# Key norms of thirteen turns moved from the delta rule to the projection stage

## What was changed

The 16 key tiles of token tiles 0 to 3 are squared on ScalarE in the projection stage as soon as they are mixed, summed over heads by fp32 products into one PSUM bank (32 rows for each turn, four turns side by side), and the roots of all 13 turns are taken at once. The state-space stage clamps and inverts them on VectorE, into a buffer that the delta rule reads. There the five steps are left out of the first 13 turns; `kinv` stays, with four products of 32 rows by 128 instead of eight of 64 by 64. The order strings are not touched.

```diff
@@ -113,6 +113,8 @@
+KEY_ROWS = 2 * GC
+NKEYS = LAST_AT // TB
 RW_COLS = ("w0", "a0", "k_k", "k_a", "r_k", "lnx_g", "lnx_b")
...
@@ -171,6 +173,8 @@
+        self.norms = self.x0[:, 0:(NKEYS // 4 + 2) * TB]
+        self.pick = self.x0[:, (NKEYS // 4 + 2) * TB:(NKEYS // 4 + 3) * TB].rearrange("p (j c) -> p j c", c=KEY_ROWS)
...
@@ -182,6 +186,24 @@
+        self.norms_ready = e.sem("norms_ready")
+
+    def norm_of(self, s, width):
+
+        at_ = s % 4 * KEY_ROWS
+        return self.norms[at_:at_ + KEY_ROWS, s // 4 * TB:s // 4 * TB + width]
+
+
+def whole_keys(u):
+
+    flat = u[:].rearrange("p k t -> p (k t)")
+    pick = flat[:, 0:HP * KEY_ROWS].rearrange("p (j c) -> p j c", c=KEY_ROWS)
+    return pick, flat[:, 2 * NOUT * L:2 * NOUT * L + 4 * TB]
+
+
+def key_blocks(x):
+
+    return [x[0:P, 0:NKEYS // 4 * TB], x[0:NKEYS % 4 * KEY_ROWS, NKEYS // 4 * TB:(NKEYS // 4 + 1) * TB]]
...
@@ -448,6 +470,9 @@
+        key_out, key_mm = e.sem("key_out"), e.sem("key_mm")
+        pick, key_norms = whole_keys(u)
+        kk = poles.before_CA[:, KD * TW:(KD + 3) * TW].rearrange("p (i t) -> p i t", t=TW)
+        KEYS = [i for i, t in enumerate(TILES) if KU + KR <= t[2] < KU + 2 * KR and t[3] < NT - 1]
...
@@ -622,6 +649,7 @@
+                sp.dma_start(pick, ins["masks"][:, MASKS_W + 2 * HP * P:MASKS_W + 2 * HP * P + HP * KEY_ROWS].rearrange("p (j c) -> p j c", c=KEY_ROWS)).then_inc(poles.par_in, 16)
                 for to, name in poles.loads():
...
@@ -680,6 +708,7 @@
                 pool.wait_ge(ssum_ready, NT)
+                pool.wait_ge(key_mm, len(KEYS))
                 step("CA")
                 pool.sem_inc(poles.CA_ready, 1)
...
@@ -740,6 +769,23 @@
+                def squared_keys(i):
+
+                    if i not in KEYS:
+                        return
+                    n, j = KEYS.index(i), TILES[i][2] - KU - KR
+                    act.wait_ge(poles.par_in, 16 * poles.LOADS)
+                    act.wait_ge(z_ready, z_count(i) + 1)
+                    if n >= 3:
+                        act.wait_ge(key_mm, n - 2)
+                    act.activation(kk[:, n % 3], zo[:, place(i), :], ACT.Square, scale=home.col["k_k"][:, j:j + 1]).then_inc(key_out, 1)
+
+                def key_roots():
+
+                    act.wait_ge(key_mm, len(KEYS))
+                    for to, x in zip(key_blocks(key_norms), key_blocks(fills[0])):
+                        act.activation(to, x, ACT.Sqrt).then_inc(key_out, 1)
...
@@ -804,7 +850,10 @@
                     for _ in PASSES[p][0]:
                         own_share(i)
+                        squared_keys(i - 2)
                         i += 1
+                    if b == PASS3 - 2:
+                        key_roots()
...
@@ -963,8 +1012,25 @@
+                def key_sums(i):
+
+                    if i not in KEYS:
+                        return
+                    n, (_, _, m, x) = KEYS.index(i), TILES[i]
+                    pe.wait_ge(poles.par_in, 16 * poles.LOADS)
+                    pe.wait_ge(key_out, n + 1)
+                    at_ = x * TW
+                    while at_ < (x + 1) * TW:
+                        s, end = at_ // TB, min((at_ // TB + 1) * TB, (x + 1) * TW)
+                        to = fills[0][s % 4 * KEY_ROWS:(s % 4 + 1) * KEY_ROWS, at_ - s * TB + s // 4 * TB:end - s * TB + s // 4 * TB]
+                        last = pe.matmul(to, pick[:, m - KU - KR], kk[:, n % 3, at_ - x * TW:end - x * TW], start=(n == 0 and s < 4), stop=(n == len(KEYS) - 1))
+                        at_ = end
+                    last.then_inc(key_mm, 1)
+
                 def fill(n):
 
+                    if n == 0:
+                        pe.wait_ge(key_out, len(KEYS) + 2)
                     if n >= 2:
                         pe.wait_ge(drive.fill_out, n - 1)
...
@@ -1019,6 +1085,7 @@
                             fill(FILLS_AT[b][k])
+                    key_sums(i - 4)
                     if i in (3, 4):
...
@@ -1455,7 +1522,8 @@
-STATE_ONLY = ["AqbT", "AqkT", "Yv", "Y", "rT", "rk", "sg", "bonus", "sx", "bb", "g"]
+KEY_NORM = ["kk2", "ss", "nrm", "nmax", "inv"]
+STATE_ONLY = KEY_NORM + ["AqbT", "AqkT", "Yv", "Y", "rT", "rk", "sg", "bonus", "sx", "bb", "g"]
...
@@ -1846,10 +1919,10 @@
                     elif step == "nmax":
                         after("act", "nrm", s)
-                        dve.tensor_scalar(n8[:, 0:W], n8[:, 0:W], L2_EPS, None, ALU.max).then_inc(prep_dve, 1)
+                        dve.tensor_scalar(home.norm_of(s, W), home.norm_of(s, W), L2_EPS, None, ALU.max).then_inc(prep_dve, 1)
                     elif step == "inv":
                         after("dve", "nmax", s)
-                        dve.reciprocal(n8[:, 0:W], n8[:, 0:W]).then_inc(prep_dve, 1)
+                        dve.reciprocal(home.norm_of(s, W), home.norm_of(s, W)).then_inc(prep_dve, 1)
...
@@ -2001,8 +2074,7 @@
                     elif step == "nrm":
                         after("pe", "ss", s)
-                        after("pe", "kinv", s - 1)
-                        act.activation(n8[:, 0:W], sum_k[:, 0:W], ACT.Sqrt).then_inc(prep_act, 1)
+                        act.activation(home.norm_of(s, W), sum_k(s), ACT.Sqrt).then_inc(prep_act, 1)
...
@@ -2129,15 +2201,17 @@
                         after("act", "kk2", s)
                         wait_side_free("ss", s)
                         for j in range(HP):
-                            for h in HALF:
-                                last = pe.matmul(sum_k[h, 0:W], every4[h, j, h], v3(B["kk2"], W)[h, j], start=(j == 0), stop=(j == HP - 1))
+                            last = pe.matmul(sum_k(s), pick[:, j], v3(B["kk2"], W)[:, j], start=(j == 0), stop=(j == HP - 1))
                         last.then_inc(prep_pe, 1)
                     elif step == "kinv":
-                        after("dve", "inv", s)
+                        if is_full(s):
+                            after("dve", "inv", s)
+                        else:
+                            until(home.norms_ready, 4)
                         wait_side_free("kinv", s)
+                        rows = slice(s % 4 * KEY_ROWS, (s % 4 + 1) * KEY_ROWS)
                         for j in range(HP):
-                            for h in HALF:
-                                last = pe.matmul(v3(side[1], W)[h, j], spread_k[h, j, h], n8[h, 0:W], start=True, stop=True)
+                            last = pe.matmul(v3(side[1], W)[:, j], spread_k[rows, j], home.norm_of(s, W), start=True, stop=True)
                         last.then_inc(prep_pe, 1)
...
@@ -2324,6 +2398,10 @@
+    row = np.arange(P)[None, None]
+    ms += [(row % KEY_ROWS == GC * head[:, None] + j).reshape(P, -1)]
+    row = row[:, :, 0:KEY_ROWS]
+    ms += [((row // GC == head[:, None]) & (row % HP == j)).reshape(P, -1)]
...
@@ -2371,7 +2449,8 @@
-                sp.dma_start(row4, ins["masks"][:, MASKS_W:MASKS_W + HP * P].rearrange("p (j c) -> p j c", c=P)).then_inc(row_in, 16)
+                for i, to in enumerate((row4, row_k)):
+                    sp.dma_start(to, ins["masks"][:, MASKS_W + i * HP * P:MASKS_W + (i + 1) * HP * P].rearrange("p (j c) -> p j c", c=P)).then_inc(row_in, 16)
...
@@ -2417,10 +2496,10 @@
-                act.wait_ge(row_in, 16)
-                for to, n in ((row_k, "k_k"), (row_g, "lnx_g")):
+                act.wait_ge(row_in, 32)
+                for to, of, n in ((row_k, row_k, "k_k"), (row_g, row4, "lnx_g")):
                     for j in range(HP):
-                        last_ = act.activation(to[:, j], row4[:, j], ACT.Copy, scale=home.col[n][:, j:j + 1])
+                        last_ = act.activation(to[:, j], of[:, j], ACT.Copy, scale=home.col[n][:, j:j + 1])
                     last_.then_inc(rows_ready, 1)
...
@@ -2435,12 +2514,14 @@
                 gelu(3)
+                act.wait_ge(home.norms_ready, 2)
                 channels(2)
...
+                act.copy(home.pick.rearrange("p j (h i) -> p j h i", i=GC), home.every4.rearrange("p j (h c) -> p j h c", c=HD)[:, :, :, 0:GC])
...
@@ -2504,6 +2585,11 @@
                 link(dve.tensor_copy(HS[:, :, :, 0:SB], last[:, :, :, NOWN:]))
                 moved_on(HS[:, :, :, 0:SB], h0[:, :, :, 0:SB], [a[:] for a in few])
                 dve.sem_inc(end_ready, 1)
+                for to, x in zip(key_blocks(home.norms), key_blocks(whole_keys(u)[1])):
+                    dve.tensor_scalar(to, x, L2_EPS, None, ALU.max).then_inc(home.norms_ready, 1)
+                dve.wait_ge(home.norms_ready, 2)
+                for x in key_blocks(home.norms):
+                    dve.reciprocal(x, x).then_inc(home.norms_ready, 1)
                 for m in range(KU):
                     dve.wait_ge(g_sig, m + 1)
                     dve.tensor_tensor(mine[:, m], mine[:, m], sg[:, m], ALU.mult).then_inc(g_out, 1)
```

More of the change, by code:

```diff
@@ L148, in __init__ @@
         self.R_ready, self.CA_ready = e.sem("R_ready"), e.sem("CA_ready")
-    LOADS = 9 + 7
+    LOADS = 9 + 7 + 1
     def loads(self):
@@ L407, in pole_parameters, with project_in @@
```

(15 more changed lines are left out.)

## What the kernel has to compute

```python
z = zr + (prev - zr) * shift_mu                      # projected rows, mixed with the row before
r, k, v = z[..., :c1], z[..., c1:c2], z[..., c2:c3]
...
kk = (k * k_k).reshape(hs)                           # 8 heads of 64
kk = kk / jnp.maximum(jnp.sqrt(jnp.sum(kk * kk, axis=-1, keepdims=True)), L2_EPS)
...
def step(S, inp):
    r_t, w_t, k_t, v_t, kk_t, a_t = inp
    sa = jnp.einsum('bhvk,bhk->bhv', S, -kk_t)
    S = (S * w_t[:, :, None, :] + sa[..., None] * (kk_t * a_t)[:, :, None, :]
         + v_t[..., None] * k_t[:, :, None, :])
    return S, jnp.einsum('bhvk,bhk->bhv', S, r_t)
```

## Where the time went without the edit

| | before |
|---|---|
| median of 3 runs | 1106.94 us (1104.31 to 1152.69) |
| the profiled execution | 1114.46 us |
| its span on the slowest core (core 2) | 1112.7 us |
| spans of the 8 cores | 1096.4 to 1112.7 us |
| PE, DVE, ACT, POOL busy | 992.8, 775.3, 537.9, 376.9 us |
| mean granted clock, cores 0 to 3 and 4 to 7 | 0.940 and 0.964 |

### Profiler output for the unedited kernel

One profiled execution on the slowest core, in us unless ns is written; L12 is line 12 of the kernel. 1 busy time (PEld: TensorE's weight loads), 2 busy tenths in 40 slices (PEclk: granted clock), 3 DMA queues, 4 the chain that ended last, 5 costly groups with the idle time before them and its releaser, 6 DMA issues. The chain is left out here.

```text
span 1112.7 us, 33787 instructions; the slowest of 8 cores (1096.4 to 1112.7 us)
## 1 busy us (share of the span) xinstructions
PE 992.8 (89%) x14354; PEld 950.4 (85%) x14354; DVE 775.3 (70%) x1544; ACT 537.9 (48%) x1122; POOL 376.9 (34%) x524
## 2 busy tenths in 40 slices
PE   5799799999999828698889888889988999999996
PEld 5799799999998727587888888889878999999995
DVE  5657884965354883587988978887755688886453
ACT  5342252224553324575767767656544444444452
POOL 0000679950395510433434434343340132330000
PEclk9899899999998969699999999988886899999998
DMA  7833564273453270113130101210007356556621
GB/s 198 233 96 80 126 189 140 64 181 116 138 119 95 74 167 17 38 44 100 35 88 25 46 26 27 69 36 20 4 12 219 106 187 185 180 174 191 189 88 40
DMA packets 124966, 115.84 MB, mean 104 GB/s; under 512 B 30464, under 2 KB 111488, under 8 KB 124800
## 3 DMA queue, kind: packets, MB, share of 16 engines
q1 hardware_dynamic: 124816, 113.68, 36.4%
HBM read 95.77 MB, written 16.71 MB: 101 GB/s over the span
## 5 line engine op out<-in xcount | busy, mean ns | idle before, releaser
L1015 PE MATMUL in_pp<-in_x_hi,in_w_hi 128*128 128x416 f32 (+1 forms) x352 | 132.7, 377 | 31.1 <-DVE in_w_lo L815 31.1
L1016 PE MATMUL in_pp<-in_x_lo,in_w_hi 128*128 128x416 f32 (+1 forms) x352 | 126.1, 358 | 0.0
L1017 PE MATMUL in_pp<-in_x_hi,in_w_lo 128*128 128x416 f32 (+1 forms) x352 | 126.0, 358 | 0.0
L2190 PE MATMUL rw_ring<-rw_XD,rw_Dpt 64*64 64x128 f32 (+1 forms) x1584 | 96.4, 261 | 15.6 <-DVE rw_Dpt L1900 15.1
L1015 PEld LDWEIGHTS in_pp<-in_x_hi,in_w_hi 128*128 128x128 f32 x352 | 69.1, 196 | 35.9 <-DVE in_w_lo L815 22.8
L742 ACT ACTIVATE home_zo<-in_zrow,in_rest 128x416 f32<-128x416 f32 (+1 forms) x50 | 31.8, 636 | 135.9 <-issue 82.5
L2190 PEld LDWEIGHTS rw_ring<-rw_XD,rw_Dpt 64*64 64x64 f32 x1584 | 77.9, 137 | 21.5 <-DVE rw_Dpt L1900 18.5
L815 DVE TENSOR_TENSOR in_w_lo<-home_raw,in_w_hi 128x1024 fp32r<-128x1024 f32 x38 | 56.5, 1487 | 53.6 <-ACT in_w_hi L709 53.2
L1376 PE MATMUL tail_bank<-tail_xn_hi,tail_w_hi 128*128 128x264 f32 (+1 forms) x272 | 79.5, 292 | 0.0
L1376 PE MATMUL tail_bank<-tail_xn_lo,tail_w_hi 128*128 128x264 f32 (+1 forms) x272 | 78.2, 287 | 0.0
L1376 PE MATMUL tail_bank<-tail_xn_hi,tail_w_lo 128*128 128x264 f32 (+1 forms) x272 | 78.1, 287 | 0.0
(11 more groups left out here) (443 smaller groups left out, 3291.3 us busy)
## 6 DMA issues: line engine op xcount, KB each, us to landing
home_raw<-in_w_in SPq DMA_DIRECT2D x38, 512.0 KB, 4.6
early_raw<-in_w_gate SPq DMA_DIRECT2D x15, 512.0 KB, 4.2
early_raw<-in_w_val SPq DMA_DIRECT2D x15, 512.0 KB, 3.7
scratch_zr<-home_zo SPq DMA_DIRECT2D x36, 208.0 KB, 2.4
home_raw<-in_w_down SPq DMA_DIRECT2D x8, 512.0 KB, 3.6
early_raw<-in_w_down SPq DMA_DIRECT2D x8, 512.0 KB, 3.8
home_raw<-scratch_zr SPq DMA_DIRECT2D x7, 576.0 KB, 5.2
home_raw<-in_w_gate SPq DMA_DIRECT2D x7, 512.0 KB, 4.3
```

Of the source, the lines that this page charges most:

```text
L1015: pe.matmul(out, wh[:, k, :], of_slot(xh, x, k), start=(k == 0), stop=False)
L1016: pe.matmul(out, wh[:, k, :], of_slot(xl, x, k), start=False, stop=False)
L1017: mm = pe.matmul(out, wl[:, k, :], of_slot(xh, x, k), start=False, stop=(k == KD - 1))
L2190: last = pe.matmul(out[HALF[1 - i] if crossed else h, j, :], l[h, j], by, start=alone or (opens and n == 0 and j == 0), stop=alone or (clo ...
```

## A guess before measuring

TensorE's work plus waiting was taken to bound the delta rule, TensorE alone the projection. Gains of 17 to 25 us over 13 turns and 2 or 3 at the start, against 11 paid, net 8 to 17 less: 1095 us, 1081 to 1110.

## Timing with the edit

Change in run time: +2.2%.

The changed kernel takes 1129.59 us (median of 4 runs, 1128.16 to 1130.67) where the kernel before took 1105.72 us beside it: a ratio of 1.0219, 95% interval 1.0196 to 1.0243. It is slower by some 24 us. The prediction said 1095 us. In some executions, whatever the kernel, the cores of one die or of both show a lower granted clock and take some per cent longer (one of the four of the kernel before, 1152.69 us); the ratios here leave such executions out.

What follows compares the result with a forecast made beforehand.

Steps and rivals of the forecast that it cites:

- The floor of TensorE falls by 0.85 us a turn, and a half to one more microsecond of waiting goes: Delta rule: eight sums leave TensorE, 0.85 us a turn; 0.5 to 1 us of its 2.4 us waiting goes too.
- the 17 to 25 us: Delta rule: total gain claimed over 13 turns, at 1.3 to 1.9 us a turn.
- no engine was full: Delta rule: of a 20 us turn, TensorE is busy 17.6 us, VectorE 17.1, ScalarE 13.7; TensorE waits some 2.4.
- GpSimd has room for its later start: Projection: GpSimd's later start was taken to fit in its room; no time was charged for it.
- The sums in the projection, 11 us or less: Projection: 16 tiles of fp32 sums, about 0.7 us each on TensorE, cost 11 us; less if pieces overlap.
- TensorE was busy for 80 of 80 us: Projection: TensorE was busy throughout the profiled window, so work added to it there lengthens the kernel.
- The start of the stage, 2 or 3 us: Start of the delta rule: 2 or 3 us gained, where the first norms were waited for.
- The way to the other side: Dependent products hold the turn, which gains only 0.85 us; projection pays 11 us plus square stalls: 1112 us, no separate chance.

## Looking back

### Why the prediction was wrong

It forecast 8 to 17 us less, from 19 to 28 us gained in the delta rule and 11 us paid in the projection. The kernel took 24 us more, outside its range.

- **"The floor of TensorE falls by 0.85 us a turn, and a half to one more microsecond of waiting goes": this step failed.** It treated a turn of 20 us, of which TensorE was busy 88%, as a floor plus waiting. With the five norm steps left out of the 13 turns and nothing added to the projection (the norms constants), the kernel took 1111.21 us against 1108.23 (ratio 1.0036, 1.0017 to 1.0055), so the 17 to 25 us were not there at all. With the squares, the sums and the root put back into the turns of the changed kernel the time stayed where it was, 1129.29 against 1129.59 us: this work of ScalarE and TensorE had been done in slack. TensorE's sums stood directly ahead of a product that waits for a transpose of VectorE: 0.8 us of wait a turn with them, 1.7 without. VectorE's clamp and reciprocal were not put back by themselves; that they were free too rests on the first of these runs alone.
- **That no engine was full was read rightly, and its consequence was not drawn.** Then steps that wait for each other set the length of a turn, and only work among those counts. Which steps they are was not settled. VectorE's steps on the inverse are near to them: with the 2 us of its steps `ld` and `L` (the scan over the decays) moved a few places back in its order the kernel took some 23 us more, with TensorE's wait moved to the next step, and other steps moved too.
- **"GpSimd has room for its later start": this step failed, a term put at nothing, and it is the larger part of the measured outcome.** GpSimd had the room; VectorE beside it had not, nor TensorE behind VectorE. With nothing but this step held in the kernel before, the kernel took 1120.76 us, ratio 1.0118 (1.0094 to 1.0141): eight operations of VectorE that TensorE needs took 14.16 us instead of 4.46. In the changed kernel they took 11.74 us, and TensorE's work across that pass boundary 28.3 us instead of 14.7 (medians of the 8 cores). On the slowest core 7.9 us of this were pauses, and most of the other 5.9 us a granted clock that had fallen to 0.50 after them. With the hold taken out of the changed kernel the eight operations took 4.46 us and the stretch 14.7 us again, and the kernel 1119 to 1122 us, though the squares, now with one buffer instead of three, made TensorE wait 3 to 5 us longer for them. The Trainium skill, page "SBUF — State Buffer", section "Who interferes with whom", has VectorE and GpSimd share one port pair, held by one of them for a whole instruction, and has them contend when VectorE has two inputs in SBUF and GpSimd reads there too. The slowed operations are of that kind: in the delta rule, beside GpSimd's 0.69 us operation, started 0.03 us earlier, VectorE's step `b`, a product of two tiles in SBUF, took 0.53 us longer.
- **The sums in the projection, 11 us or less: within what was said, and half of it in effect.** By the pace of the tiles 9 us, so the pieces in different column groups saved something, not much. But that TensorE was busy for 80 of 80 us held for that window and not for the stage: in the first 330 us it waited some 25 us for the low parts of the weights, and with the sums 6 us less (medians). Up to the last product of the second pass they cost 5 us.
- **The start of the stage, 2 or 3 us: better than said, and lost again.** The first `kkn` came 6.5 us into the delta rule instead of 11.1. By the 14th the gain was gone (274.3 us into the stage against 274.1), the full turns took 2.5 us more, and the stage ended 2 us longer.
- **The way to the other side** named a turn that gives back only its 0.85 us, the sums, and stalls behind the squares, 1112 us. That waiting would not shrink was right; but the turns did not give the 0.85 us either, the stall behind the squares was 2.5 us, and the step on GpSimd was not in it.

The main cause of the outcome: of about 24 us, 19 are in the projection. Some 13.6 of these come from the GpSimd step that was held until the squares had been read: it slowed VectorE's eight operations from 4.46 to 11.74 us, TensorE paused for them, and its clock fell after the pauses. Holding the step alone, in the kernel before, moved the projection's end by as much, 13.4 us. Some 5 us come from 16 groups of fp32 sums. The delta rule, from which the work was taken, gave nothing back: it took 2 us more. The last 3 us do not show in the stages' medians.

Open: which steps set a turn. The kernels without the squares, sums and root in the turns, whether GpSimd's step `aT` was free to start beside VectorE's `b` or held behind it, have 266.5 to 267.9 us for the 13 turns, those with them 261.6 to 264.4 us; two readings of one and the same delta rule differ by 2.5 us, so a difference of 3 us is near the noise. Also open is what costs 2.5 us in the full turns, where only the form of the sums and of the spreading products changed: the kernels with the new form took 78 to 79 us there (87.0 with VectorE's order changed), those with the old one 76.3 and 76.4.

### What to carry to other kernels

Before work is moved from one stage to another, find for each piece the wait that follows it on its own engine: where the engine waits right behind it for another, the piece is free where it is, and it can cost up to its full time in a stage whose engine seldom pauses. A busy share of 88% is not a floor. And for every buffer that a change borrows, ask which step is held back by it, what that step will then run beside, and who waits for the engine that it slows.

### What the runs showed of the hardware

- VectorE operations with both inputs in SBUF took far longer beside GpSimd's elementwise operations: 128x400 at 0.65 us alone, 3.0 us at worst beside GpSimd operations of 2.3 to 2.8 us; 128x512 `b` 0.67 and 1.20 us. The Trainium skill, page "SBUF — State Buffer", section "Who interferes with whom", calls it an exclusive lock, held for a whole instruction, under which the other engine is blocked and not throttled. The 3.0 us at worst fit this: 2.35 us more, about one whole operation of GpSimd.
- TensorE idled for 5.4 us in four pauses between 278 and 289 us; from 286 to 299 us its granted clock was 0.50, and products of 400 columns took 0.54 us. From 299 to 310 us, where it did not pause, the clock was 0.98. In the kernel before, without the pauses, it was 1.00 and such a product took 0.34 us. The same work took 28.5 us instead of 14.7: 7.9 us of pauses, and 5.9 us that for the most part go with the lower clock.
- Leaving 5 steps out of 13 turns took 39 us of ScalarE's busy time and 7 us of TensorE's out of a stretch of 200 us, and that stretch still held ten turns, as it did before.
